# Second-layer input: from transposes on TensorE to transposing DMAs, a two-layer decoder trunk on eight cores

## The edit

For steps 2 and 3, the loads as rows, the transposes on TensorE and the copies on ScalarE are gone. In their place:

- a buffer `hxb` in HBM, bf16, 1040 x 1024;
- GpSimd issues one casting DMA, `hx` to `hxb` (HBM to HBM), where it issued the 9 or 8 loads. For step 3 it also waits for "x turned", 2;
- SyncE waits for "branch done", k, 1 and for the rounded rows, issues 8 transposing DMAs, each 1040 or 1024 rows by 128 channels of `hxb` into a row of `xTb`, waits for all of them, waits for the last `ff1`, and copies `xTb` to `T` by two DMAs, as before step 1.

`xTb` becomes another name for `hv`, whose rows are 1040 long and not 1024; the path before step 1 differs by that alone.

```diff
+    hxb = nc.dram_tensor("hxb", [PT + SP_, D], BF16, kind="Internal").ap()
...
-    xb = B2[:, :].rearrange("p (i d) -> p i d", i=9)
-    xTb = B2[:, 0:8 * PT].rearrange("p (c t) -> p c t", c=8)
+    xTb = hv
...
                     else:
+                        n = PT + SP_ if has_samples(k + 1) else PT
                         for i in range(n_tiles(k + 1)):
                             q.wait_ge(*at("stored", k - 1, i))
-                            engine.dma_start(out=xb[tile_rows(i), i, :], in_=hx[STEPS[k + 1][1], i * 128:i * 128 + tile_width(i), :]).then_inc(
-                                *landed(f"x_in_{i}", ("xb", k + 1, i)))
+                        if k > 1:
+                            q.wait_ge(*at("x turned", k))
+                        engine.dma_start(out=hxb[0:n, :], in_=hx[STEPS[k + 1][1], 0:n, :]).then_inc(
+                            *landed("x_rounded", ("x rounded", k + 1)))
...
-                turned = g == 3 and k + 1 < NSTEP and STEPS[k + 1][0] > 0
                 for i in order:
                     ff2(k, g, i)
-                    if turned and i < NT128:
-                        transpose_x(k + 1, i)
-                if turned and has_samples(k + 1):
-                    transpose_x(k + 1, NT128)
...
                 norm_sums(k, 2, i)
                 norm_root(k, 2, i)
-                if shown:
-                    x_turned(k + 1, i)
...
+                else:
+                    q.wait_ge(*at("branch done", k, 1))
+                    q.wait_ge(*at("x rounded", k + 1))
+                    for kc in range(8):
+                        engine.dma_start(out=xTb[:, kc, 0:n], in_=hxb[0:n, kc * 128:(kc + 1) * 128],
+                                         transpose=True).then_inc(*landed("x_turned", ("x turned", k + 1)))
+                    q.wait_ge(*at("x turned", k + 1))
                 for w in range(len(blocks(k))):
                     q.wait_ge(*at("f1", k, 3, 7, w))
-                for h in range(2):
-                    engine.dma_start(out=T[:, :, h * 512:(h + 1) * 512], in_=xTb[:, :, h * 512:(h + 1) * 512]).then_inc(
-                        *landed(f"x_moved_{h}", *[("x in T", k + 1, 4 * h + j) for j in range(4)]))
+                for t0, t1 in ((0, 512), (512, n)):
+                    engine.dma_start(out=T[:, :, t0:t1], in_=xTb[:, :, t0:t1]).then_inc(
+                        *landed(f"x_moved_{t0}", *[("x in T", k + 1, i) for i in range(t0 // 128, (t1 + 127) // 128)]))
```

More of the change, by code:

```diff
@@ L493, in _ @@
                         for kc in range(8):
-                            engine.dma_start(out=xTb[:, kc, :], in_=xT1[kc * 128:(kc + 1) * 128, :]).then_inc(
+                            engine.dma_start(out=xTb[:, kc, 0:PT], in_=xT1[kc * 128:(kc + 1) * 128, :]).then_inc(
                                 *landed(f"x_in_{kc}", ("xTb", kc)))
                     else:
+                        n = PT + SP_ if has_samples(k + 1) else PT
                         for i in range(n_tiles(k + 1)):
                             q.wait_ge(*at("stored", k - 1, i))
-                            engine.dma_start(out=xb[tile_rows(i), i, :], in_=hx[STEPS[k + 1][1], i * 128:i * 128 + tile_width(i), :]).then_inc(
-                                *landed(f"x_in_{i}", ("xb", k + 1, i)))
+                        if k > 1:
+                            q.wait_ge(*at("x turned", k))
+                        engine.dma_start(out=hxb[0:n, :], in_=hx[STEPS[k + 1][1], 0:n, :]).then_inc(
+                            *landed("x_rounded", ("x rounded", k + 1)))
     @block.tensor
@@ L535, in transpose_tile @@
             ins.then_inc(*up("pe_transposed", key, *ev))
[L537 to L540, removed]
         def transpose_h(k, i):
@@ L743, in _ @@
             else:
-                for h in range(2):
-                    if STEPS[k][0] == 0:
-                        q.wait_ge(*at("x in T", k, 4 * h))
                 for i in order:
@@ L857, in turned @@
                 *up("act_turned", ("taken", key), *ev))
-        def x_turned(k, i):
-            turned(("xt", k, i), i, ("x in T", k, i))
         def h_turned(k, i):
@@ L1099, in _ @@
                     sample_row(("f2", k, g, 8))
-            shown = k + 1 < NSTEP and STEPS[k + 1][0] > 0
             for i in range(7):
@@ L1109, in _ @@
             norm_root(k, 2, 7)
[L1110 to L1113, removed]
             if k + 1 < NSTEP:
@@ L1661, in _ @@
                                          in_=spool[l_, h * 8:(h + 1) * 8, 1:15, :]).then_inc(*landed("state_out"))
[L1662 to L1665, removed]
+            if k + 1 < NSTEP:
+                n = PT + SP_ if has_samples(k + 1) else PT
+                if STEPS[k + 1][0] == 0:
+                    for kc in range(8):
+                        q.wait_ge(*at("xTb", kc))
+                else:
+                    q.wait_ge(*at("branch done", k, 1))
+                    q.wait_ge(*at("x rounded", k + 1))
+                    for kc in range(8):
+                        engine.dma_start(out=xTb[:, kc, 0:n], in_=hxb[0:n, kc * 128:(kc + 1) * 128],
+                                         transpose=True).then_inc(*landed("x_turned", ("x turned", k + 1)))
+                    q.wait_ge(*at("x turned", k + 1))
                 for w in range(len(blocks(k))):
                     q.wait_ge(*at("f1", k, 3, 7, w))
-                for h in range(2):
-                    engine.dma_start(out=T[:, :, h * 512:(h + 1) * 512], in_=xTb[:, :, h * 512:(h + 1) * 512]).then_inc(
-                        *landed(f"x_moved_{h}", *[("x in T", k + 1, 4 * h + j) for j in range(4)]))
+                for t0, t1 in ((0, 512), (512, n)):
+                    engine.dma_start(out=T[:, :, t0:t1], in_=xTb[:, :, t0:t1]).then_inc(
+                        *landed(f"x_moved_{t0}", *[("x in T", k + 1, i) for i in range(t0 // 128, (t1 + 127) // 128)]))
             for i in range(nt):
```

## The computation

```python
def trunk_layer(x, ...):
    proj = x @ w_in                                   # (B, T, 9216)
    u, v, bg, cg, xb, xc, gates = jnp.split(proj, IN_SPLITS, axis=-1)
    ha, vn = chunk_mixer(u, v, ...)                   # spatial gating, LN(v) in chunks of 128
    hb, new_conv = conv_mixer(bg, cg, xb, ...)
    hc, new_pool = pool_mixer(xc, ...)
    merged = gt[:, :, 0] * (ha @ w_proj_a) + gt[:, :, 1] * (hb @ w_proj_b) + gt[:, :, 2] * (hc @ w_proj_c)
    h = layer_norm(ALPHA * x + merged @ w_o, ln1_g, ln1_b)
    f = jnp.square(jax.nn.relu(h @ w_ff1)) @ w_ff2
    return layer_norm(ALPHA * h + f, ln2_g, ln2_b), new_conv, new_pool, vn

for l in range(2):
    xp, ... = trunk_layer(xp, ...)                    # prompts
    xs, ... = trunk_layer(xs, ...)                    # samples
```

## Where the time went without the edit

| | before |
|---|---|
| median of 3 runs | 2670.29 us (2463.09 to 2939.97) |
| the profiled execution | 2461.91 us |
| its span, slowest core | 2460.4 us (all cores 2458.2 to 2460.4) |
| TensorE matmul busy | 2426.1 us, 99% |
| VectorE, ScalarE, GpSimd busy | 54%, 30%, 11% |
| mean granted TensorE clock | 0.998 on every core |

### One profiled run, no edit

The page is one execution under the profiler, slowest core; times in us unless marked ns, Lnnn a source line. Parts: engine busy times, 40 slices in busy tenths (PEclk is TensorE's granted clock), DMA queues, the critical chain, the costliest instruction groups (busy, mean ns, idle before and its releaser), DMA issues.

```text
span 2460.4 us, 38903 instructions; the slowest of 8 cores (2458.2 to 2460.4 us)
## 1 busy us (share of the span) xinstructions
PE 2426.1 (99%) x13916; PEld 1301.0 (53%) x13916; DVE 1318.4 (54%) x2275; ACT 745.8 (30%) x1422; POOL 281.6 (11%) x343
## 2 busy tenths in 40 slices
PE   6999999999999999999999999999999999999998
PEld 2666665555444444444456666655554444444443
DVE  3744657444873464633578256473357725555335
ACT  2231326222521121611343223272234212225132
POOL 3011100100011110010011111101001111100000
PEclk9999999999999999999999999999999999999999
DMA  9677874685774586576566868647657557755551
GB/s 142 89 131 93 155 104 65 107 116 76 164 100 70 71 140 84 73 100 90 93 104 112 130 102 143 86 60 107 92 78 126 72 82 96 131 72 69 69 86 68
DMA packets 318143, 242.77 MB, mean 99 GB/s; under 512 B 9170, under 2 KB 301266, under 8 KB 317924
## 3 DMA queue, kind: packets, MB, share of 16 engines
q0 software_dynamic: 296896, 189.85, 59.3%
q1 hardware_dynamic: 21060, 50.45, 5.9%
HBM read 397.97 MB, written 23.60 MB: 171 GB/s over the span
## 4 chain that ended last, share of the span: by engine, by line
PE 96%; DVE 1%; ACT 1%; DMA 1%; issue 1%; POOL 0%; DVEq 0%; ACTq 0%; POOLq 0%
PE ps L524 94%; DMA T<-xT 1%; PE ps L534 1%; PE ps L633 1%; PE ps L558 0%; PE ps L551 0%; ACT T L855 0%; ACT xctm L941 0%; POOL T L425 0%; DVE R L1423 0%; POOL ring L426 0%; DVE fb L1466 0%; DVE stat L1148 0%; ACT fa L962 0%; DVE stage L1412 0%
## 5 line engine op out<-in xcount | busy, mean ns | idle before, releaser
L524 PE MATMUL ps<-T,ring 128*128 128x384 bf16 (+2 forms) x7680 | 1394.8, 338 | 4.0 <-DVE B L1480 1.5
L524 PEld LDWEIGHTS ps<-T,ring 128*128 128x128 bf16 x7680 | 745.9, 98 | 584.1 <-issue 7.2
L524 PE MATMUL ps<-ring,B 128*128 128x512 bf16 x2560 | 561.7, 379 | 0.9 <-DVE B L1225 0.6
L524 PEld LDWEIGHTS ps<-ring,B 128*128 128x128 bf16 x2560 | 248.1, 98 | 296.0 <-issue 6.4
L1434 DVE TENSOR_TENSOR B<-fa,ps 128x512 bf16<-128x512 f32 (+2 forms) x320 | 185.6, 583 | 246.2 <-ACT fa L962 245.9
L962 ACT ACTIVATE fa<-ps 128x512 f32<-128x512 f32 (+2 forms) x320 | 163.2, 514 | 426.0 <-PE ps L524 423.3
L920 ACT ACTIVATE fa<-ps 128x384 f32<-128x384 f32 (+2 forms) x240 | 123.2, 515 | 473.9 <-PE ps L524 364.1
L524 PE MATMUL ps<-B,ring 128*128 128x384 bf16 (+2 forms) x1280 | 246.9, 338 | 0.0
L1221 DVE TENSOR_TENSOR fb<-fa,ps 128x384 f32<-128x384 f32 (+1 forms) x160 | 93.4, 584 | 242.6 <-PE ps L524 242.3
L410 POOL DMA_DIRECT2D ring<-w_in x128 | 112.5, 891 | 750.1 <-PE ps L524 750.0
L524 PEld LDWEIGHTS ps<-B,ring 128*128 128x128 bf16 x1280 | 125.2, 98 | 98.1
(11 more groups left out here) (123 smaller groups left out, 1421.3 us busy)
## 6 DMA issues: line engine op xcount, KB each, us to landing
ring<-w_in POOLq DMA_DIRECT2D x128, 512.0 KB, 9.7
ring<-w_ff POOLq DMA_DIRECT2D x64, 512.0 KB, 14.5
ring<-w_ff POOLq DMA_DIRECT2D x32, 1024.0 KB, 11.1
ring<-w_proj_a POOLq DMA_DIRECT2D x16, 512.0 KB, 10.3
ring<-w_pp POOLq DMA_DIRECT2D x16, 512.0 KB, 5.9
R<-x_p SPq DMA_DIRECT2D x16, 512.0 KB, 7.5
ring<-w_proj_b POOLq DMA_DIRECT2D x16, 512.0 KB, 11.6
ring<-w_o POOLq DMA_DIRECT2D x8, 1024.0 KB, 10.5
```

Source lines behind the costliest of these rows:

```text
L524: ins = engine.matmul(out, a, b, start=m == 0, stop=m == n - 1)
```

## Forecast, written ahead of the run

The prediction took TensorE's instruction stream as the one bound. Saving 3.85 us into step 2 and 3.57 into step 3, with nothing added, gave 2461.9 - 7.4 = 2454.5 us; range 2450 to 2500, likeliest case 2452 to 2458.

## Timing with the edit

New time over old: 0.9971, so close to no change.

| | before | after |
|---|---|---|
| median | 2463.2 us (8 runs) | 2455.8 us (8 runs) |
| ratio after / before | | 0.9971, 95% interval 0.9958 to 0.9984 |
| span of the profiled execution, slowest core | 2460.4 us | 2454.0 us |
| TensorE matmul busy | 2426.1 us | 2418.3 us |
| mean granted TensorE clock | 0.998 | 0.997 to 0.998 |

The gain is 0.29%, some 7 us; with 2% as the measure it is no change.

What follows compares the result with a forecast made beforehand.

Steps and rivals of the forecast that it cites:

- The saving on TensorE: Borders into steps 2 and 3: without transposes, TensorE's stream shortens by 3.85 and 3.57 us, together 7.4 us.
- Nothing from ScalarE, GpSimd and PSUM: Off the path: dropping 17 ScalarE copies, sixteen GpSimd DMA issues and the PSUM banks held gains nothing.
- VectorE does not take it back: Group 3's ff2 tiles: rival has VectorE's 3.80 us a tile costing 5 us; half or more of gain lost, chance 0.05.
- The rounding: GpSimd's casting DMA to HBM in step 1: issued at 1071.3, 22 us long, done about 1094, latest 1105.
- The turning: Transposing DMAs before the border into step 2: about 25 us of all engines, done near 1180, hidden.
- the piece count on the turned side: Transposing DMAs' price if 32-byte pieces per partition are counted: 458 us of all engines, run over 3200 us.
- it decides at 42 us: Before first v tiles of steps 2 and 3: turning costs time only beyond 42 us of all engines, twice.
- the free share of before: DMA engines' unused time in the old profile: 33 us from 1094 to 1210, 9 more until 1224.
- a DMA share near 1.0 from 1090 to 1210: Sign, before the border into step 2, that would show the prediction wrong: DMA engines nearly full.
- the deadline for the copy: Into step 2: copy to T must start by 1224.2, 13.6 us before the first v tile.
- late turning: Rival before first v tiles of steps 2 and 3: 2457 to 2511 us, chance 0.12; later still, 0.14.
- The weights: Rival inside groups 2 and 3: slow turning delays weight loads past 19 us cover, 2465 to 2495; chance counted with late turning.

Runs made afterwards that it cites:

- e_pe_dummy: Changed kernel with the 136 transposes put back on TensorE, results copied by nobody; 2462.96 us, 7.7 more than the control and 0.6 more than before.
- two sets: Changed kernel with the eight transposing DMAs done twice in a row into the same buffer; 2455.75 us, ratio to before 0.9968.
- three sets: Changed kernel with the eight transposing DMAs done three times in a row into the same buffer; 2456.39 us, ratio to before 0.9961.
- e_turn4: Changed kernel with the eight transposing DMAs done four times in a row (four sets); 2485.31 us, ratio to before 1.0096.

## Review

### Why the prediction held, step by step

**The saving on TensorE** was worked out as 3.85 + 3.57 = 7.4 us. The trace has 3.96 + 3.56, the medians 7.4, and putting the transposes back costs 7.6 once and, three times, 15.5 over before. Taking the distance of starts, 0.45 us for eight, and not the listed 0.61 was right: with 0.61 the sum would have been some 10 us.

**Nothing from ScalarE, GpSimd and PSUM**: held (e_pe_dummy). The count of GpSimd's DMAs was off: 17 loads go and two roundings come.

**VectorE does not take it back**: held. Step 1's border was a true model of the other two.

**The rounding** was sized at 22 us, done at 1094 and at the latest 1105. It took 29.5 us and was done at 1102: inside the bound, a third above the value. The one issue takes 0.56 us, not 0.87.

**The turning** was put at 25 us of all engines between 6 and 57 (and 458); it takes 22 to 41, with a median of 32, and the second of two sets 14 to 19. So the value was low and the two nearer bounds were good; the piece count on the turned side (458 us) is not how it is paid. The value itself was a choice between bounds that lay ten times apart, and that it came near is in part luck. The end was put near 1180 and was 1161.

The Trainium skill, "DMA: Bandwidth & Descriptors", section "Latency and other measured facts", has 261 GB/s for a transposing DMA with a non-contiguous middle dimension, an estimated 8 us for 2.1 MB; the trace does not agree, with 2.13 MB in about 59 us of wall time beside the weights, 36 GB/s, and 33 us of all engines on that core. The Trainium skill, "VectorE: DVE Perf Modes", section "The three transpose paths", has 1309 ns for a block of 128 x 128; here 64 blocks took 59 us of wall time, 0.92 us each, and 0.34 to 0.64 us of all engines each, and the warning drawn from that figure did not come true.

**The step that failed is the point of decision**, "it decides at 42 us". Up to the issue of the copy into step 2, three sets cost up to 0.543 x 143 = 78 us of all engines (core 6) and were hidden, and so were four sets at 70 to 75 us on five cores. On the three cores that waited, four sets cost 83, 91 and 95 us. So it decides near 80 us here. Three terms of the 42 were off. First, the free share of before is not the room: with the turning the two queues' shares added to 1.43, so work went in where the sum left nearly none. The sign "a DMA share near 1.0 from 1090 to 1210" was no sign of loss either: with two and three sets the two queues' shares added to 1.08 to 1.29 over that stretch, and nothing waited. Second, a later set is cheaper than the first: with two sets 14 to 19 us against 21 to 36, on all eight cores. The second runs where the weights leave the engines more empty; that this is the reason is not shown. Third, the deadline for the copy was taken from the landing of its second half, 13.6 us. The first v tiles need the first half alone, which landed 4.9 us after its issue on core 0 of three sets, so an issue some 5.5 us ahead is in time. At 57 us I had the run at 2485; by the runs with two and three sets it would have stayed near 2456. So the chance of 0.26 for a late turning rested on a cover drawn too narrow. By the prediction's own sum the core whose turning cost 41 us would have been at that edge; it had issued its set by 1153. The mechanism and its form (a wait for `T<-B` at the border, the stores issued in a bunch behind it) are what e_turn4 shows.

**The weights**: named with 19 us of cover and a load of 1 MB at 11 us. The turning made it 16.7 us (21.5 on the worst core), and four sets 19.8; the cover of 19 us on top of 11 holds all of these.

Not tried: turning the h tiles, whose 272 transposes stand between TensorE's matmuls in the same way, by DMA too. A set's DMAs landed 14 to 21 us after their issue beside the weights, and h is wanted by the first `ff1` as soon as its last tile is normed.

### What to carry to other kernels

Where TensorE is the one bound, the worth of work taken off it is the distance between the starts around it, not its listed length; here 0.45 us for eight transposes. A replacement by DMA is free as long as its bytes land before their first use and the transfers beside it keep their own cover. So judge it by time from the earliest start to the first use and by which part of the last copy is used first, and test the cover by doing the transfer twice and three times. A neighbour border that already works in the new way is the best model there is.

### What was not expected of the hardware

- The second of two sets of the same eight transposing DMAs was issued in 21 to 28 us where the first took 38 to 50, and cost 14 to 19 us of all engines against 21 to 36. The weights' queue, which shares the engines, was emptier in between; that it is the cause was not shown.
- With all the same rows, turning costs little more wall time than copying (medians over the cores of 45 and 41 us to issue), but 22 to 37 us of the engines against 14 to 15.
- The same eight DMAs end at quite different times on the eight cores: with three sets the copy was issued between 1208 and 1233, with four sets three cores waited 24 to 26 us and four did not at all. The slowest core sets the time, so a cover has to be read on all of them.
